# The expert stage's hidden tile turned by TensorE and ScalarE in place of VectorE

## The diff under test

The transposes of `hid` move from VectorE to TensorE. Eight PE transposes of 128x128 per expert, against the identity, are issued after `m2(e+1)` and before `turn_tokens(e+2)`. They write the two PSUM banks (4 and 5) that the down product of the same expert overwrites afterwards. ScalarE copies each bank to `hidT` (two copies of 128x512), after its copy of `m1(e+1)` and before the SiLU of the next expert's first corner. The down product now waits for these two copies. The 16 VectorE transposes of each expert are gone.

```diff
--- before.py
+++ after.py
@@ -1536,7 +1536,6 @@
 B11, B12, B21, B22 = range(4)
 KH1 = KD // 2
 TOK = CAP // 2
-SQUARE = 32
 PER = 4
 
 
@@ -1563,13 +1562,13 @@
     first_half, second = slice(0, HALF), slice(HALF, 2 * HALF)
 
     with ExitStack() as held, stage(
-            nc, "xe0", "xe1", "xe_turned", "xeT_kept", "hidT_kept",
+            nc, "xe0", "xe1", "xe_turned", "xeT_kept", "hid_turned", "hidT_kept",
             "m1_done", "m2_done", "m6_done", "m5_done", "m7_done", "m3_done", "m4_done", "down_used",
             "t1_made", "t2_made", "t3_made", "t4_made", "s_made", "m1_kept", "u2_kept", "m5_kept",
             "c11_made", "c22_made", "c12_made", "silu_ready", "hid_parts", "one_loaded",
             "ye_kept", "scattered", "last_made", "eights", "indexed", "replaced", "placed", "lists_turned", "lists_kept",
             "reversed", "chosen") as \
-            (xe0, xe1, xe_turned, xeT_kept, hidT_kept,
+            (xe0, xe1, xe_turned, xeT_kept, hid_turned, hidT_kept,
              m1_done, m2_done, m6_done, m5_done, m7_done, m3_done, m4_done, down_used,
              t1_made, t2_made, t3_made, t4_made, s_made, m1_kept, u2_kept, m5_kept,
              c11_made, c22_made, c12_made, silu_ready, hid_parts, one_loaded,
@@ -1745,10 +1744,18 @@
                     pe.wait_ge(t4_made, 2 * (e + 1))
                     block_product(in_z(e), xeT[e % 2][:, KH1:, high], t2, False).then_inc(m4_done, 1)
 
-                def down_product(e):
-                    pe.wait_ge(hidT_kept, 16 * (e + 1))
+                def turn_hidden(e):
+                    pe.wait_ge(hid_parts, 4 * (e + 1))
                     if e:
                         pe.wait_ge(ye_kept, e)
+                    for k in range(KD):
+                        last = nc.tensor.transpose(ps[:, 4 + k // 4, (k % 4) * P:(k % 4 + 1) * P],
+                                                   hid[:, k * P:(k + 1) * P], core.c("ident", P))
+                        if k % 4 == 3:
+                            last.then_inc(hid_turned, 1)
+
+                def down_product(e):
+                    pe.wait_ge(hidT_kept, 2 * (e + 1))
                     for k in range(KD):
                         c = k // 2
                         if k % 2 == 0:
@@ -1761,8 +1768,7 @@
                             last.then_inc(down_used, 1)
 
                 def last_down():
-                    pe.wait_ge(hidT_kept, 16 * N_EXP)
-                    pe.wait_ge(ye_kept, final)
+                    pe.wait_ge(hidT_kept, 2 * N_EXP)
                     for i in range(2):
                         for k in range(KD):
                             pe.wait_ge(landed[8 + k // 2], 16 * N_EXP)
@@ -1793,6 +1799,7 @@
                     if e < final:
                         m1(e + 1)
                         m2(e + 1)
+                    turn_hidden(e)
                     if e + 2 < N_EXP:
                         turn_tokens(e + 2)
                     if e < final:
@@ -1852,6 +1859,11 @@
                     silu(4 * e + 3, in_z(e)[0:TOK, :])
                     if e < final:
                         keep_m1(e + 1)
+                    if e:
+                        act.wait_ge(down_used, PER * e)
+                    for i in range(2):
+                        act.wait_ge(hid_turned, 2 * e + i + 1)
+                        nc.scalar.activation(hidT[:, i * HALF:(i + 1) * HALF], ps[:, 4 + i, :], ACT.Copy).then_inc(hidT_kept, 1)
                     if e < final:
                         silu_11(e + 1)
                     if e + 2 < N_EXP:
@@ -1915,21 +1927,13 @@
                     dve.wait_ge(silu_ready, n + 1)
                     nc.vector.tensor_tensor(to, sg[TOK:, n % 2, :], right, ALU.mult).then_inc(hid_parts, 1)
 
-                def turn_hidden(e, a):
-                    hid_k, hidT_k = (x.rearrange("p (k n) -> p k n", k=KD) for x in (hid, hidT))
-                    if e:
-                        dve.wait_ge(down_used, PER * e)
-                    dve.wait_ge(hid_parts, 4 * e + 3 + a)
-                    for q in (2 * a, 2 * a + 1):
-                        for j in range(4):
-                            nc.vector.transpose(hidT_k[j * SQUARE:(j + 1) * SQUARE, :, q * SQUARE:(q + 1) * SQUARE],
-                                                hid_k[q * SQUARE:(q + 1) * SQUARE, :, j * SQUARE:(j + 1) * SQUARE]).then_inc(hidT_kept, 1)
-
                 def corner_11(e):
                     dve.wait_ge(m2_done, e + 1)
                     dve.wait_ge(m1_kept, e + 1)
                     nc.vector.tensor_tensor(snap_m1[:], snap_m1[:], in_v, ALU.add).then_inc(c11_made, 1)
                     dve.wait_ge(c11_made, e + 1)
+                    if e:
+                        dve.wait_ge(hid_turned, 2 * e)
                     part(4 * e, hid[0:TOK, first_half], snap_m1[TOK:, :])
 
                 for w in range(2):
@@ -1949,10 +1953,8 @@
                     nc.vector.tensor_tensor(snap_u2[:], snap_u2[:], in_w, ALU.add).then_inc(c12_made, 1)
                     dve.wait_ge(c12_made, e + 1)
                     part(4 * e + 2, hid[0:TOK, second], snap_u2[TOK:, :])
-                    turn_hidden(e, 0)
                     dve.wait_ge(m4_done, e + 1)
                     part(4 * e + 3, hid[TOK:, first_half], in_z(e)[TOK:, :])
-                    turn_hidden(e, 1)
                     if e == final:
                         break
                     for w in range(2):
```

## What the kernel has to compute

```python
def expert_choice_ffn(h, w_router, w_gate, w_up, w_down):
    cap = CAPACITY_FACTOR * S // N_EXPERTS            # 128
    aff = jax.nn.softmax(jnp.einsum('bsd,de->bse', h, w_router), axis=-1)
    gate, idx = lax.top_k(aff.transpose(0, 2, 1), cap)
    xe = jax.vmap(lambda hb, ib: hb[ib])(h, idx)
    hid = jax.nn.silu(jnp.einsum('becd,edf->becf', xe, w_gate)) * jnp.einsum('becd,edf->becf', xe, w_up)
    ye = jnp.einsum('becf,efd->becd', hid, w_down) * gate[..., None]
    return # ye added to the rows idx of a zero (S, D) array
```

## Where the time went without the edit

| | us |
|---|---|
| median of 3 runs | 4069.26 (4066.97 to 4070.35) |
| profiled execution, its own time | 4070.35 |
| its span | 4067.8 |
| PE (TensorE matmul) busy | 3781.3 (93%) |
| DVE (VectorE) busy | 2655.5 (65%) |
| ACT (ScalarE) busy | 902.2 (22%) |
| mean granted TensorE clock | 0.973 |

### Profiler output for the unedited kernel

How to read it: one execution, slowest core, us unless ns; L and a number is a source line. 1 busy time by engine, 2 the same in 40 slices (tenths; PEclk the granted TensorE clock), 3 DMA queues, 4 the chain that set the end, 5 groups by cost and what they waited for, 6 DMA issues and landing times. The chain is left out here.

```text
span 4067.8 us, 41875 instructions
## 1 busy us (share of the span) xinstructions
PE 3781.3 (93%) x16116; PEld 1727.0 (42%) x16116; DVE 2655.5 (65%) x3557; ACT 902.2 (22%) x1736; POOL 547.6 (13%) x415
## 2 busy tenths in 40 slices
PE   6989995999997998996999999799988999999998
PEld 3444442333333444442333333344476444444443
DVE  6788736888885588966688888455443253333676
ACT  2253321111111234331211111233343110000000
POOL 2000002111111000001111110100020022222541
PEclk9999997999998999998999999899998999999999
DMA  8210317999995631055799998311010211111454
GB/s 303 79 42 1 125 78 283 348 350 349 350 349 178 230 102 42 1 205 207 273 349 356 341 352 333 101 31 36 16 44 11 79 47 52 42 42 42 174 204 165
DMA packets 186964, 682.49 MB, mean 168 GB/s; under 512 B 16656, under 2 KB 80784, under 8 KB 137616
## 3 DMA queue, kind: packets, MB, share of 16 engines
q1 hardware_dynamic: 177264, 646.27, 42.5%
q0 software_dynamic: 9504, 33.56, 3.3%
HBM read 637.83 MB, written 41.94 MB: 167 GB/s over the span
## 5 line engine op out<-in xcount | busy, mean ns | idle before, releaser
L1704 PE MATMUL ps<-w_raw,h_act 128*64 128x512 f32 x2048 | 456.5, 598 | 6.2 <-ACT h_act L1809 6.2
L1757 PE MATMUL ps<-w_down,h_act 128*128 128x512 f32 x960 | 417.2, 592 | 0.6 <-DVE h_act L1925 0.6
L1704 PE MATMUL ps<-w_t,h_act 128*64 128x512 f32 x1536 | 342.0, 594 | 0.0
L3416 PE MATMUL ps<-h_act,arena_two 128*128 128x512 f32 x704 | 313.2, 592 | 1.8 <-ACT h_act L435 1.0
L963 DVE SCALAR_TENSOR_TENSOR y<-y,par_one 128x1024 f32<-128x1024 f32 x240 | 307.2, 1280 | 2.6
L1704 PEld LDWEIGHTS ps<-w_raw,h_act 128*64 128x64 f32 x2048 | 148.8, 138 | 300.3 <-issue 300.3
L1757 PEld LDWEIGHTS ps<-w_down,h_act 128*128 128x128 f32 x960 | 180.1, 190 | 217.6 <-issue 215.2
L3416 PE MATMUL ps<-arena_two 128*128 128x512 f32 x528 | 237.3, 592 | 0.0
L1925 DVE STREAM_TRANSPOSE h_act<-h_act 32x256 f32<-32x256 f32 x512 | 223.3, 436 | 20.9 <-DVE h_act L1916 0.5
L2258 PE MATMUL ps<-h_act,arena_two 128*128 128x512 f32 x544 | 235.1, 592 | 1.0 <-DVE h_act L446 1.0
L630 PE MATMUL ps<-h_act,arena_a 128*128 128x512 f32 x512 | 221.6, 593 | 4.4 <-DVE h_act L446 2.0
(11 more groups left out here) (487 smaller groups left out, 5838.8 us busy)
## 6 DMA issues: line engine op xcount, KB each, us to landing
w_raw<-in_w_gate SPq DMA_DIRECT2D x128, 1024.0 KB, 7.0
w_raw<-in_w_up SPq DMA_DIRECT2D x128, 1024.0 KB, 9.5
w_down<-in_w_down SPq DMA_DIRECT2D x128, 1024.0 KB, 8.3
arena_two<-in_ffn_w_down SPq DMA_DIRECT2D x44, 1024.0 KB, 4.9
arena_two<-in_ffn_w_up SPq DMA_DIRECT2D x22, 1024.0 KB, 5.1
arena_b<-in_w_ada SPq DMA_DIRECT2D x32, 512.0 KB, 5.6
arena_b<-in_w_ada_T SPq DMA_DIRECT2D x32, 512.0 KB, 4.4
arena_two<-in_w_in SPq DMA_DIRECT2D x21, 512.0 KB, 4.0
```

The lines of the kernel that those rows point to most:

```text
L1704: last = nc.tensor.matmul(out[w * TOK:(w + 1) * TOK, :], left[:, k, :], right[:, w, k, :], start=begins and k == 0, stop=k == KH1 - 1, ski ...
L1757: last = nc.tensor.matmul(ps[:, 4 + i, :], hidT[:, k * P:(k + 1) * P], down[:, c, k % 2, i * HALF:(i + 1) * HALF], start=(k == 0), stop=(k ...
L3416: last = nc.tensor.matmul(ps[:, q % 8, :], left[:, k, :], right[k], start=k == 0, stop=k == KH - 1)
```

## Forecast, written ahead of the run

TensorE was taken to set the pace in the expert stages, 100.00 of 100 us busy. The terms 40.6 + 3.8 - 8 gave +36 us, 4105 us, with a range of 4092 to 4119.

## On the chip

The kernel now needs 0.52% more time.

| | before | after |
|---|---|---|
| median | 4068.83 us (5 runs) | 4087.03 us (5 runs, 4085.80 to 4096.09) |
| ratio of the runs | 1 | 1.0052, 95% interval 1.0041 to 1.0064 |
| span of the profiled execution | 4067.8 us | 4091.6 us |
| PE busy | 3781.3 us | 3813.7 us |
| DVE busy | 2655.5 us | 2438.3 us |

The change makes the kernel slower, by 18 us between the medians and by 17 to 26 us by the interval of the ratio. It takes 217 us of work from VectorE, gives ScalarE 36 us and TensorE 32 us, and the time follows TensorE.

A forecast was written before the change was run, and what follows sets the result against it.

The forecast's parts named there:

- VectorE's relief: Middle of an expert stage: DVE transposes hold TensorE up by next to nothing, so taking them away gives nothing.
- The price per expert: Down product starts about 2.3 us after the new transposes begin, against 0.85: 1.45 us more for 28 experts, 40.6 us.
- The last but one expert of each layer: No token transposes fill the wait for the copies there: about 1.9 us each, 3.8 us added.
- The last expert of each layer: TensorE's 7.16 us wait shrinks: 3.1 us saved, about 1 more by the clock; 8 us for two layers.
- The strongest way to the other side: Matmuls paced by DVE's or DMAs' traffic; only last experts' saving remains: about 4060 us; chance of faster 0.02.

## Afterwards

### Why the prediction had the direction right and the size wrong

**The main cause.** The change slowed the kernel because it put eight 128x128 transposes per expert on TensorE, the one engine that was full in the expert stages (100.00 of 100 us busy at full clock). Added alone to the kernel before, read by nobody, they lengthened each expert by 0.87 us, from 38.94 to 39.81, and the kernel by a ratio of 1.0062, to 4092.61 us from the 4070.36 of the kernel before run beside it; it lacks the gain at the last experts. The whole change lengthens an expert by 1.06 us; the other 0.19 is TensorE waiting for the second of ScalarE's two copies.

**VectorE's relief is worth nothing in the middle of a stage.** This step was right. VectorE's busy time fell from 85.09 to 60.83 us in 100, and nothing came of it, because before the change its transposes had ended at 1007.72 us, half a microsecond ahead of the down product that reads them (1008.23). The Trainium skill, page "VectorE: DVE Perf Modes", section "The three transpose paths", lists the choice made here: TensorE turns a full 128x128 tile but writes it to PSUM, VectorE turns 32x32 blocks only and writes them to SBUF. The trace agrees, and shows what the first choice carries with it: two copies of 595 ns per expert from PSUM to SBUF.

**The price per expert was the step that missed.** The prediction took the cost to be the chain from the first transpose through both copies to the down product, 2.3 us less the 0.85 us of the token transposes, 1.45 us for each of 28 experts, 40.6 us in all. The kind of chain was right, its size wrong. With the transposes themselves at 0.85 us, this left 0.60 us per expert for TensorE's wait for the copies. The transposes cost 0.87 us, and the wait 0.19: the wait is the term that was mis-sized, by a factor of three. The chain's pieces as priced (0.8 to the first copy, 1.2 for the two copies, 0.2 for the last handover) add up to 2.2 and not to 2.3. In the trace the second copy overlaps the end of the first, so that two copies of 595 ns take 1.09 us and not 1.2; the first copy starts 0.75 us after the first transpose; and the last handover takes 0.05 us and not 0.2. The chain is 1.89 us, the token transposes ahead of a down product (of the expert after next; TensorE does them before and after the change) are 0.82 us, and the difference is 1.07 us. Over 28 experts the term shrinks from 40.6 to about 29 us, and this is most of what the forecast was too high by.

**What the chain costs is not what it is made of.** Read as a chain, the copies look like the larger part (1.09 of 1.89 us). They are not what is paid: while ScalarE copies, TensorE does the token transposes, which it has to do anyway. With the copies taken off the path by turning `hid` between `m1` and `m2`, the expert grew to 40.12 us instead of shrinking from 40.01. With the token transposes put first, so that they covered nothing, it grew to 40.88 us.

**The last but one expert of each layer** was priced at 1.9 us, with no token transposes to fill the wait; it took 1.64 us more. The step was right in kind and a little high. Here the wait is the larger part: with the transposes added alone this expert grew by 0.57 us, which leaves 1.07 for the wait.

**The last expert of each layer** was forecast to save 3.1 us by an earlier start and about 1 us by the clock, 8 us for two layers. The direction was right and both terms were too small: the product started 3.78 us earlier and ran 2.19 us shorter, at 2.4 GHz throughout, where before the granted clock had fallen to its lower level behind an idle stretch of 7.16 us. The earlier start was priced too low for two reasons. Counted from the trace before (silu up to 1273.39 us, the part 0.69) and the chain as forecast (2.3), the product would start at 1276.4 us and not at the 1276.8 that the forecast put down; and the chain took 1.89 us. That the clock gives this much every time isn't shown: in two other kernels with the same short waits, three last down products of four still took 15.6 to 15.7 us. With the last expert alone turned by TensorE and ScalarE, all others as before, the kernel took 4059.91 us, a ratio of 0.9980 (0.9970 to 0.9990) to the same 4070.36 us.

**The sum.** The forecast was 40.6 + 3.8 - 8 = +36 us, 4105 us with a range of 4092 to 4119; the kernel took 4087.03. The traces show +10.0 us in the first expert stage and +10.5 in the second, 20.6 us; the medians differ by 18.2 us and the profiled spans by 23.8. By term they are +29.2 where 40.6 were forecast, +3.3 for 3.8, and -11.9 for -8. By cause, worked out from the pieces above, the transposes add some 25.6 us, the waits for the copies 7.5, and the last experts give back 11.9. That is 0.6 more than the traces show, since the first expert of a layer grew by 0.54 and 1.03 us only. The last 3 us between the spans lie outside the two stages, where the change touches nothing, 1.3 of them ahead of the first. They were not tested.

**The strongest way to the other side**, that a TensorE shown as full was paced by other engines or by transfers and would take the transposes in slack, is ruled out by the transposes added alone: 0.87 us per expert, against at most 0.2 if there had been slack.

### What to carry to other kernels

When one engine is busy for the whole of a stage, price a move by what it adds to that engine, in the distance between two rounds of the loop, before looking at any chain through others; a chain costs only what the full engine can't cover with work it has to do anyway. The same change can be wrong in the steady rounds and right in the last one, where the full engine has run out of work and waits: here one edit was worth +1.06 us in each middle round and -6.0 us in the last, and kept for the last alone it made the kernel faster. Take the length of a group of equal instructions from a group in the trace, not as a multiple of one.

### What the runs showed of the hardware that was not expected

- A switch between products of 64 and of 128 columns costs TensorE a little time. In a steady stretch the next matmul starts after 0.43 us; across a switch it starts after 0.52 (lines below, from the kernel before, 128 columns to 64), and the one behind it after 0.48. That is about 0.15 us for a switch, and an additional pair of them, 0.3, is what the expert had left over beside the 0.87 of the transposes when these stood between `m1` and `m2` (0.31). The weight loads show the switch larger than it is, 0.95 us between two instead of 0.43 (1021.22 to 1022.17): in a steady stretch the load runs one matmul ahead, and at a switch it starts only when the matmul before it is nearly done. The Trainium skill, page "TensorEngine Tiling (Array Packing)", section "Key Properties", says that changing the tiling mode drains the engine; the trace agrees in kind.

```profile
1021.65 0.59 PE L1757 MATMUL ps<-w_down,h_act 128*128 128x512 f32 x1
1022.17 0.65 PE L1704 MATMUL ps<-w_t,h_act 128*64 128x512 f32 x2
```

- Sixteen transposes in a row did not lower the granted clock, which stayed 1.00 (2.4 GHz) over all stretches of the middle of the stage.
- GpSimd's scatter took, from 700 to 1250 us, a mean of 4647 ns before and 1586 ns after, and 1587 ns with TensorE's transposes added alone, when VectorE still turned `hid`. Before, it began while VectorE was in a subtraction of 128x2048 elements (870.14 to 874.62 us below), and with the transposes added alone it began in a gap of VectorE's (second view). The one exception there, at the last expert, points the same way: at 1273.74 us the scatter began inside such an instruction and took 5.55 us. It is off the path in all three, and that VectorE's instruction is the cause was not tested.

```profile
870.14 4.48 DVE L1899 TENSOR_TENSOR w_t<-w_raw,w_t 128x2048 f32<-128x2048 f32 x2
...
870.50 3.38 POOL L1680 DMA_INDIRECT x_rows<-h_act,idx  x1 [15.39 <-DVE h_act L1969]
```
```profile
1034.85 1.59 POOL L1680 DMA_INDIRECT x_rows<-h_act,idx  x1 [15.41 <-DVE h_act L1982]
...
1035.28 2.29 DVE L1910 TENSOR_TENSOR w_t<-w_raw,w_t 128x2048 f32<-128x2048 f32 x1 [0.72 <-PE ps L1704]
```

- The gain by the clock in the last down product is likely, not certain. Behind the wait of 7.16 us it took 16.2 to 16.5 us in the four cases seen (two stages of the kernel before, two with the transposes added alone). With the waits of 1.49 and 0.80 us it took 14.0 us in five of eight, and 15.6 to 15.7 in the other three, partly at the lower clock. What tells these apart was not tested.
